# Which engine makes the first one-hot matrices of the expert gates: VectorE by compare, or ScalarE by square and Relu

### Which function is being tuned?

```python
def peer_ffn(x, w_q, sub_keys, u, v):
    q = (x @ w_q).reshape(B, S, PEER_HEADS, 2, hq)
    s_half = jnp.einsum('bshpc,hpkc->bshpk', q, sub_keys).astype(jnp.float32)
    top_s, top_i = lax.top_k(s_half, PEER_TOPK)
    cand_s = top_s[..., 0, :, None] + top_s[..., 1, None, :]
    cand_i = top_i[..., 0, :, None] * PEER_N_KEYS + top_i[..., 1, None, :]
    best_s, best_pos = lax.top_k(cand_s.reshape(B, S, PEER_HEADS, n_cand), PEER_TOPK)
    experts = jnp.take_along_axis(cand_i.reshape(B, S, PEER_HEADS, n_cand), best_pos, axis=-1)
    gate = jax.nn.softmax(best_s, axis=-1)
    ...
        h = jax.nn.gelu(jnp.einsum('ted,td->te', u[ec], xc))
        return jnp.einsum('te,ted->td', gc.astype(h.dtype) * h, v[ec])
```

### What was edited?

The first one-hots of a batch were one VectorE compare of 128x1024: key equal to ramp. Now ScalarE makes them for all batches, in place in the same buffer: for each of the eight tokens an activation Square of (key minus ramp), with the token's key as bias column, and then one activation Relu of (1 minus square) over the batch's 1024 columns. Between the two it waits for its own squares. A new semaphore tells TensorE that they are ready. The second one-hots stay on VectorE. ScalarE makes batches 0 and 1 after it has copied out the turned keys, and batch b + 2 ahead of copying out the gates of batch b.

```diff
@@ TensorE.cross
         nc.tensor.wait_ge(k.hot.sem, k.hot.at(b + 1))
+        nc.tensor.wait_ge(k.first_hot.sem, k.first_hot.at(b + 1))
@@ ScalarE.peer
             for b in v.batches[2 * (r - HALF)]:
+                self.first_hots(v, b + 2)
                 self.stage_gates(v, b)
             self.activate(v, r)
             if r == HALF:
...
+                nc.scalar.wait_ge(k.slotted.sem, k.slotted.at(TT))
+                self.first_hots(v, 0)
+                self.first_hots(v, 1)
             for b in v.batches[2 * (r - HALF) + 1]:
+                self.first_hots(v, b + 2)
                 self.stage_gates(v, b)
@@ ScalarE
+    def first_hots(self, v, b):
+
+        k, nc = self.k, self.k.nc
+        if b >= BATCHES:
+            return
+        if b >= 2:
+            nc.scalar.wait_ge(k.crossed.sem, k.crossed.at(b - 1))
+        for t in range(BATCH):
+            at = b * BATCH + t
+            squared = nc.scalar.activation(v.firsts[:, b % 2, t, :], k.const("iota"), ACT.Square, scale=-1.0, bias=v.slots[:, 0, at:at + 1])
+        squared.then_inc(k.key_distance.up())
+        nc.scalar.wait_ge(k.key_distance.sem, k.key_distance.at(b + 1))
+        nc.scalar.activation(v.firsts[:, b % 2], v.firsts[:, b % 2], ACT.Relu, scale=-1.0, bias=1.0).then_inc(k.first_hot.up())
@@ VectorE.one_hots
-        nc.vector.tensor_tensor(v.firsts[:, b % 2], v.slots[:, 0, t0:t0 + BATCH].unsqueeze(2).to_broadcast([P, BATCH, P]),
-                                iota.unsqueeze(1).to_broadcast([P, BATCH, P]), ALU.is_equal)
```

More of the change, by code:

```diff
@@ L268, in __init__ @@
         self.hot, self.crossed, self.staged = signal("hot"), signal("crossed"), signal("gates_staged")
+        self.key_distance, self.first_hot = signal("key_distance"), signal("first_hot")
         self.gates_stored = [signal(f"gates_stored{i}", 16) for i in range(2)]
```

### Where does the old version spend its time?

The page is one execution under the profiler, slowest core; times in us unless marked ns, Lnnn a source line. Parts: engine busy times, 40 slices in busy tenths (PEclk is TensorE's granted clock), DMA queues, the critical chain, the costliest instruction groups (busy, mean ns, idle before and its releaser), DMA issues.

```text
span 4194.8 us, 78481 instructions
## 1 busy us (share of the span) xinstructions
PE 3968.2 (95%) x34162; PEld 3841.2 (92%) x34162; DVE 2775.5 (66%) x4108; ACT 1881.4 (45%) x2336; POOL 172.7 (4%) x212
## 2 busy tenths in 40 slices
PE   7989999999998999989989999899999999899999
PEld 7978999899996999979987899899998899889998
DVE  5566665665655657556545799944856699974765
ACT  4445444454443545454435544344445544334443
POOL 0011000110000000010013100000000000000000
PEclk9999999899999999999988999999999999999999
DMA  5534555345454455534541354455754455345754
GB/s 207 194 113 142 194 188 196 112 151 191 170 193 144 171 191 191 181 107 156 192 175 41 132 197 162 145 190 191 261 191 152 140 176 197 137 164 195 250 202 151
DMA packets 118630, 716.57 MB, mean 171 GB/s; under 512 B 13952, under 2 KB 19728, under 8 KB 37008
## 3 DMA queue, kind: packets, MB, share of 16 engines
q1 hardware_dynamic: 90864, 660.64, 44.7%
q10 hardware_dynamic: 26400, 43.28, 3.0%
q0 software_dynamic: 1024, 7.64, 0.5%
HBM read 690.38 MB, written 21.13 MB: 170 GB/s over the span
## 4 chain that ended last, share of the span: by engine, by line
PE 75%; DVE 15%; ACT 5%; DMA 2%; issue 2%; ACTq 1%; DVEq 0%; SPq 0%
PE psum L649 23%; PE psum L650 22%; PE psum L651 22%; DVE slab_low L1873 5%; ACT slab_high L1394 3%; DVE room L2498 2%; DVE room L2495 1%; PE psum L1039 1%; DMA peer_gates<-room 1%; DVE room L2519 1%; DVE room L2513 1%; DVE h_parts L2156 1%; PE psum L1022 1%; PE psum L1052 1%; ACT room L1642 1%
## 5 line engine op out<-in xcount | busy, mean ns | idle before, releaser
L1873 DVE TENSOR_TENSOR slab_low<-slab,slab_high 128x2048 fp32r<-128x2048 f32 x622 | 1424.3, 2290 | 866.8 <-ACT slab_high L1394 864.4
L649 PE MATMUL psum<-h_parts,slab_high 128*128 128x256 f32 x5632 | 1584.1, 281 | 55.5 <-DVE h_parts L2156 45.0
L1394 ACT ACTIVATE slab_high<-slab 128x2048 fp32r<-128x2048 f32 x630 | 1191.3, 1891 | 914.1 <-PE psum L651 786.4
L650 PE MATMUL psum<-h_parts,slab_high 128*128 128x256 f32 x5632 | 1563.9, 278 | 0.0
L651 PE MATMUL psum<-h_parts,slab_low 128*128 128x256 f32 x5632 | 1563.8, 278 | 0.0
L649 PEld LDWEIGHTS psum<-h_parts,slab_high 128*128 128x128 f32 x5632 | 1071.2, 190 | 76.2 <-issue 48.5
L649 PE MATMUL psum<-hidden_parts,slab_high 128*128 128x256 f32 x3840 | 1068.2, 278 | 25.2 <-DVE hidden_parts L2527 9.7
L650 PEld LDWEIGHTS psum<-h_parts,slab_high 128*128 128x128 f32 x5632 | 1071.1, 190 | 2.6 <-issue 2.4
L651 PEld LDWEIGHTS psum<-h_parts,slab_low 128*128 128x128 f32 x5632 | 1070.3, 190 | 0.0
L650 PE MATMUL psum<-hidden_parts,slab_high 128*128 128x256 f32 x3840 | 1061.7, 276 | 0.0
L651 PE MATMUL psum<-hidden_parts,slab_low 128*128 128x256 f32 x3840 | 1061.5, 276 | 0.0
(11 more groups left out here) (322 smaller groups left out, 3292.8 us busy)
## 6 DMA issues: line engine op xcount, KB each, us to landing
slab<-in_up SPq DMA_DIRECT2D x176, 1024.0 KB, 4.8
slab<-in_keys_up SPq DMA_DIRECT2D x128, 1024.0 KB, 4.8
slab<-in_keys_down SPq DMA_DIRECT2D x128, 1024.0 KB, 4.8
slab<-in_down SPq DMA_DIRECT2D x88, 1024.0 KB, 4.8
slab<-in_w_in SPq DMA_DIRECT2D x16, 1024.0 KB, 4.8
slab<-in_wq SPq DMA_DIRECT2D x16, 1024.0 KB, 4.8
peer_gates<-room ACTq DMA_DIRECT2D x64, 256.0 KB, 2.1
room<-peer_gates ACTq DMA_DIRECT2D x64, 256.0 KB, 4.7
```

Source lines behind the costliest of these rows:

```text
L649: nc.tensor.matmul(out, lhs[0], rhs[0], start=first, stop=False, **options)
L650: nc.tensor.matmul(out, lhs[0], rhs[1], start=False, stop=False, **options)
L1394: nc.scalar.activation(k.high[m % PARTS][:, 0:width], k.slabs[m % RING][:, 0:width], ACT.Copy).then_inc(k.rounded.up())
L1873: nc.vector.tensor_tensor(k.low[m % RING][:, 0:width], k.slabs[m % RING][:, 0:width], k.high[m % PARTS][:, 0:width], ALU.subtract).then_in ...
```

### How fast was the old version?

| what | value |
|---|---|
| median of three runs | 4190.83 us (4184.38 to 4194.3) |
| the profiled execution's own time | 4196.19 us |
| span of the profile | 4194.8 us |
| TensorE matmul busy | 3968.2 us (95%) |
| VectorE busy | 2775.5 us (66%) |
| ScalarE busy | 1881.4 us (45%) |
| mean granted clock | 0.977 |
| first one-hots, line 2495, 64 times | 77.7 us, 1214 ns each |
| second one-hots, line 2498, 512 times | 136.6 us, 339 ns each |
| multiply by the gates, line 2513, 64 times | 43.7 us |

### What was predicted before the run?

VectorE bound the windows before, ScalarE after: 113 us new plus 52 old make 165, with 10 of waits and tail 175 against 160. That is 15 us longer per window, 30 over both: 4220 us, range 4196 to 4248.

### Did it help?

Change in run time: +0.42%.

The change makes the kernel slower: 4210.03 us median of five runs (4205.71 to 4213.99) against 4190.29 us before (4184.38 to 4194.3), a ratio of 1.0042 with a 95% interval of 1.0031 to 1.0053. That is 20 us.

The account below looks back on a forecast made before the run.

Parts of the forecast that it names:

- The direction: Crossing windows of the expert stages: the bound moves from VectorE to ScalarE; slower 0.76, within 0.2% 0.12, faster 0.12.
- ScalarE's new work: Per batch in the crossing windows: eight squares 2.5 us, one Relu 1.04 us; 113 us per window.
- No table swap: ScalarE in the windows: a function table swapped between Square and the Gelu would be far worse, held unlikely; no size.
- the busy sum, the waits and the tail: ScalarE per window: 165 us of work plus 10 us of waits and tail, 175 us against 160.
- not 46: Per window: ScalarE was said to get 46 us more than the compares took on VectorE.
- squares every 0.25 us with a Relu of 0.95: Strongest way to faster: ScalarE needs 148 us, each window ends about 6 us earlier, near 4179 us; faster 0.12.
- The clock: Middle slice of a window before the change: a full granted clock was read; no size given for after.
- what a freed VectorE is worth: Crossing windows: without 38.9 us of compares VectorE keeps about 121 of 160 us; TensorE's floor is near 137.
- Waits and order: Experiments' rival, in the windows: one more semaphore and work behind first one-hots in ScalarE's strict order cause the loss; no chance given.

### Why was the prediction right, and what it mis-sized?

**The main cause.** Making the first one-hots costs ScalarE three times what it costs VectorE, 111.9 us per window where the compares took 38.9, and the change all but fills ScalarE. In the first window of gate crossings its busy time went from 51.7 to 156.6 us, while VectorE's fell by 35 us, from 152.4 to 117.3. The window grew from 162.6 to 170.1 us, the second one from 161.4 to 169.5, and the kernel from 4190.3 to 4210.0 us. The 156.6 us alone would still fit into the old window. Only with the 13.5 us in which ScalarE stands idle does the new one become longer; 5.3 of them end when a gate store has landed, 4.0 when VectorE has multiplied. So the load leaves 6 us of room, and the waits that remain take more.

That the time follows ScalarE's load was measured in both directions. With one more ScalarE pass per batch the kernel took 4262.0 us: 33.1 us of added busy time made the first window 27.7 us longer. With one Square per batch in place of eight, and every new wait kept, it took 4186.8 us: 38.5 us less busy time made the window 12.6 us shorter. The gain is smaller than what was taken away, as ScalarE then waits for its gate stores (26.1 us).

**The direction, right.** The prediction said that the bound moves from VectorE to ScalarE and gave slower a chance of 0.76. In a slice of 40 us in the middle of the window ScalarE is busy for 37.95 us where it was 12.73, and VectorE for 27.90 where it was 39.49.

**ScalarE's new work, right.** The estimate was 2.5 us for eight squares and 1.04 for the Relu, 113 us per window. The trace has 78.0 + 33.9 = 111.9 us, and eight squares end to end take 2.44 us. The key as a bias column was rightly priced from activations with such a column in an attention stage, 0.40 us for 128 columns; the squares take 0.39. The Trainium skill, "ScalarE: Activation LUTs", section "What ACT_TABLE_LOAD costs", gives 280 ns + 0.833 ns per column with a bias column, thus an estimated 387 ns for 128 columns, and says that activations in a row overlap by about 93 ns. The trace agrees: 391 ns, and (8 x 0.391 - 2.44) / 7 = 0.098 us of overlap.

**No table swap, right.** Square, Relu, Copy and the Gelu follow each other, and after the Gelu's one table load of 1.28 us just ahead of the window ScalarE loads no table there. The Trainium skill, "ScalarE: Activation LUTs", section "Table sets: the hidden batching unit", says that cheap functions such as Relu and Copy lie in every set, by which a Relu beside the Gelu needs no load; the trace agrees.

**The mis-sized term: the busy sum, the waits and the tail.** The forecast was 175 us of window against 160, so 15 more per window and 30 in all; measured were 170.1 against 162.6 and 169.5 against 161.4, 15.6 in all. The 165 us forecast for ScalarE add up the durations of its groups of activations, and so count twice where the end of one group overlaps the start of the next. The five groups add up to 163.1 us in the trace as well, but ScalarE is busy for 156.6. With 13.5 us idle, 3.5 more than the 10 that were added, that makes 170.1. And the window before was 162.6 us by the same bounds, not 160. The three corrections, -8.4, +3.5 and -2.6 us, turn 15 us into 7.5. A busy sum that was too high and waits that were too low offset each other in part, and that part of the hit is luck: 156.6 us and the 10 us of waits would have made a window only 4 us longer than before. The change's further 3.0 us of the profiled difference lie ahead of the first window, in code that is the same; the time of 4210 us was inside the range of 4196 to 4248.

Two figures beside the sum do not come out of their own terms. ScalarE gets 113 - 38.9 = 74 us more work than the compares took on VectorE, not 46. And squares every 0.25 us with a Relu of 0.95 give 32 x 2.95 + 52 = 146 us for ScalarE, not 148. The forecast of the time uses neither.

**The clock, a term that was left out.** The prediction read a full granted clock before and had no term for it after. In the first window with the change TensorE's granted clock fell four times to the lower level of 1.2 GHz, 13.7 us together; in the first window before it never did. It comes with the late slabs: TensorE's longest gap was 4.4 us (2.4 before), and right behind it the 16 matmuls of a crossing took 3.28 us in place of 1.95. The chain of waits holds 9.4 us of such work, so the clock explains at most an estimated 4.7 us (half of the 9.4) of the 7.5 by which this window grew. No run separates it from ScalarE's load. With every other batch made by ScalarE, 10.2 us of the chain were at the lower level, and that window was still 7.6 us shorter than before, so the lower clock alone doesn't make a window longer than before.

**The step that was wrong in kind: what a freed VectorE is worth.** The prediction took VectorE as the pace of the window and TensorE's 137 us as the next floor. With the compare removed and first one-hots made for two batches only, the kernel took 4177.4 us, 13 less than before, with windows of 151.3 and 153.0 us. Between VectorE and TensorE stood the gate stores: there are two staging buffers and a store is issued one batch late, so that ScalarE's copies waited 40.7 us of the first window for landings, and the slab rounding waits behind them. With those stores left out as well, the same kernel took 4141.6 us, with windows of 134.9 us and a TensorE that was busy for 40 of 40 us in a middle slice. Slabs that arrive sooner are not what was gained: in the kernel that still had its stores, no slab rounding of the first window waited for a slab to arrive. That two buffers and the late issue are the reason is read from the program and the chain of waits; a third buffer or an earlier store was not run.

So several limits lay close together. In the first window before, the chain of waits runs for 127 of 162.6 us on VectorE and for 24 us through landings of gate stores; with VectorE relieved 50 of 151.3 us are landings; with both gone 111 of 134.9 us are TensorE. The kernel before without its gate stores was not run, so what VectorE alone allows is not known. The most that this change could have won with free work on ScalarE was about 13 us.

**Waits and order, a smaller part.** With one Square per batch in place of eight, and all new waits kept, the kernel took 4186.8 us. That is 9 us more than with VectorE relieved and hardly any one-hots on ScalarE, though ScalarE was still idle for a quarter of the window. The likely reason, not tested by itself, is that its slab rounding and gate copies stand behind one-hots in strict order. The other 23 us to the change's 4210.0 go with the last 38.5 us of busy time per window (118.1 to 156.6). The landings of the stores are 27 of 170 us of the chain of waits after the change, but mostly run beside ScalarE's work: without the stores the changed kernel took 4197.6 us, 12 less. That does not undo the loss, and the kernel with VectorE relieved gained three times as much from the same cut.

### What carries over to other kernels?

Before work moves to an idle engine, price it there by rows of the same shape and operands, and add it to all that the engine does in that stage. Idle time is room only if the sum stays clearly below the window: here 38.9 us on VectorE became 111.9 on ScalarE, and ScalarE's 49 us of work left 111 us free in a stretch of 160. Half of the batches fit, and the kernel took 4181.1 us against 4190.7 before. An engine that seems saturated may have a second limit right behind it. Look for a wait that a short queue makes, as the 37.4 us that ScalarE stood idle for gate stores before the change, and ask how many periods a buffer and its late store really cover.

### What did the runs show of the hardware?

**Landings of small stores beside large loads.** Most gate stores of 256 KB landed 2.0 us after their issue, and some took 4 to 6 us. The chain of waits passes through the late landings, which the median hides.

```profile
L1807 ACTq DMA_DIRECT2D peer_gates<-room x64: 326/326/333, 2590.4 to 3724.1; - x64
...
DMA to landing us min/median/max: 2.0/2.1/5.9
```

The late ones are mostly those of stores that were issued while a weight slab of 1 MB was on its way. In the kernel before that holds for 22 of the 64 stores, of which 19 took over 3 us, with a median of 4.9; of the other 42, three did, with a median of 2.0. The lines show one: the slab's load is issued, 0.95 us later the store, and the copy that needs its buffer starts 5.0 us after that. What in the transfers delays it is open.

```profile
2622.57 0.33 SPq L2646 DMA_DIRECT2D slab<-in_keys_up  x1
...
2623.52 0.33 ACTq L1807 DMA_DIRECT2D peer_gates<-room  x1
...
2628.53 0.60 ACT L1798 ACTIVATE room<-psum 128x512 f32<-128x512 f32 x1 [3.93 <-DMA peer_gates<-room]
```

**The granted clock.** Its mean was 1.00 in the first window before, 0.96 with the change and 0.91 with one more pass, and the same 1139 matmuls were busy for 133.0, 139.2 and 149.6 us. The fences show the two windows (busy time of TensorE, its weight loads, VectorE, ScalarE and GpSimd, then the clock, the DMA share and GB/s), then one of the four stretches with the change in which the clock was at its lower level, 1.2 GHz, and a crossing before and in it.

```profile
2574.24:2736.85 162.61, 132.99 (x1139) 130.09 (x1136) 152.38 (x334) 51.73 (x64) 0.00 (x0) 1.00 0.40 141
2577.28:2747.40 170.12, 139.17 (x1139) 136.38 (x1136) 117.26 (x302) 156.59 (x351) 0.00 (x0) 0.96 0.37 131
2618.20:2621.60 3.40, 3.40 (x18) 3.40 (x17) 2.67 (x10) 3.31 (x9) 0.00 (x0) 0.51 0.20 77
```

```profile
2611.31 1.95 PE L1375 MATMUL psum<-room 128*128 128x128 f32 x16
2617.67 3.28 PE L1375 MATMUL psum<-room 128*128 128x128 f32 x16 [4.42 <-DVE room L2517]
```

TensorE's idle share doesn't tell when the clock falls: it was 18% of the window both before (29.6 of 162.6 us) and with the change (30.9 of 170.1). Nor does the length of its gaps alone. With VectorE relieved the clock stayed full right behind a gap of 3.5 us; with every other batch on ScalarE no gap was longer than 2.7 us, and it fell three times.

**Spread ahead of the windows.** The stretch ahead of the first window, the same code in all eight kernels, ended between 2568.4 and 2577.3 us in the profiles. Nearly 9 us of spread, 0.2% of the time, comes from there, so differences were read from the windows and not from spans alone.
